# Two float32 chunks of an expert's up projection, computed as 64- and 32-token products

### What does this kernel compute?

```python
N_EXPERTS = 32; TOP_K = 4; EXPERT_BLOCK = 128          # D_MODEL = D_EXPERT = 1024, 512 tokens
def expert_block(args):
    xb, e = args                                       # xb: 128 x 1024
    hu = xb @ w_up[e] + b_up[e]                        # 1024 x 2048 float32 weights
    gate = jnp.minimum(hu[..., ::2], SWIGLU_LIMIT)
    up = jnp.clip(hu[..., 1::2], -SWIGLU_LIMIT, SWIGLU_LIMIT)
    act = (up + 1.0) * gate * jax.nn.sigmoid(SWIGLU_ALPHA * gate)
    return act @ w_down[e] + b_down[e]
```

### What was edited?

Each of the four products of a plain chunk is cut by tokens: into two products of 64 tokens in chunk 0, into four of 32 tokens in chunk 4. Each part writes its own partitions of PSUM, and consecutive parts go to consecutive banks, so that they multiply different columns of the weights. The sums are the same.

```diff
                 if k in UP_WHOLE:
                     pe.wait_ge(up_loaded[k], 16 * (i + 1))
+                    tiles = 2 if k == 0 else 4
+                    rows = B // tiles
                     for a in range(4):
-                        last = mm(ps[:, a, :], x_whole[:, UP_WHOLE.index(k), :], ring[:, k % RING, a * BANK:(a + 1) * BANK],
-                                  start=False, stop=(k == KD - 1))
+                        for t in range(tiles):
+                            bank = (a + t) % 4
+                            last = mm(ps[t * rows:(t + 1) * rows, bank, :], x_whole[:, UP_WHOLE.index(k), t * rows:(t + 1) * rows],
+                                      ring[:, k % RING, bank * BANK:(bank + 1) * BANK], start=False, stop=(k == KD - 1),
+                                      skip_group_check=True)
```

### What did one profiled run look like?

How to read it: one execution, slowest core, us unless ns; L and a number is a source line. 1 busy time by engine, 2 the same in 40 slices (tenths; PEclk the granted TensorE clock), 3 DMA queues, 4 the chain that set the end, 5 groups by cost and what they waited for, 6 DMA issues and landing times.

```text
span 1746.0 us, 20598 instructions
## 1 busy us (share of the span) xinstructions
PE 1637.5 (94%) x6886; PEld 1203.2 (69%) x6886; DVE 1200.4 (69%) x1295; ACT 854.4 (49%) x769; POOL 73.8 (4%) x82
## 2 busy tenths in 40 slices
PE   4989969778999999999999999999999999999967
PEld 3778748655777677777777767767777777777646
DVE  4646683478578767777777776777777777677575
ACT  4334352224455555545555555555555554555444
POOL 0000000010000000000000000000000000000000
PEclk9999979888999999999999999999999999999989
DMA  7321312045888888888888878888888887888651
GB/s 214 100 72 73 126 35 67 25 186 216 323 340 341 321 318 341 336 322 340 331 316 339 339 314 327 337 339 332 344 337 314 336 341 310 330 330 336 259 198 48
DMA packets 109343, 460.66 MB, mean 264 GB/s; under 512 B 20609, under 2 KB 33537, under 8 KB 75969
## 3 DMA queue, kind: packets, MB, share of 16 engines
q1 hardware_dynamic: 92128, 442.40, 65.0%
q0 software_dynamic: 9360, 16.80, 2.7%
q10 hardware_dynamic: 7824, 1.07, 0.5%
HBM read 456.54 MB, written 20.97 MB: 273 GB/s over the span
## 4 chain that ended last, share of the span: by engine, by line
PE 88%; DVE 7%; ACT 2%; DMA 2%; issue 1%; ACTq 1%; POOLq 0%; SPq 0%; DVEq 0%
PE ps L1268 44%; PE ps L1288 13%; PE ps L1313 7%; PE ps L1025 6%; PE ps L1246 3%; PE ps L1172 3%; PE ps L1370 3%; PE ps L1284 2%; PE ps L1240 2%; PE ps L1303 1%; DMA zs<-hn_rows,gather_idx 1%; DVE att_s L1598 1%; DVE xres L1903 1%; ACTq L656 1%; DVE in_lo L1435 1%
## 5 line engine op out<-in xcount | busy, mean ns | idle before, releaser
L1676 DVE TENSOR_TENSOR w_lo<-ring,w_hi 128x2048 fp32r<-128x2048 f32 x192 | 434.4, 2288 | 161.8 <-ACT w_hi L845 161.8
L845 ACT ACTIVATE w_hi<-ring 128x2048 fp32r<-128x2048 f32 x192 | 366.9, 1917 | 293.2 <-PE ps L1268 263.2
L1680 DVE TENSOR_TENSOR w_lo<-ring,w_hi 128x2048 fp32r<-128x2048 f32 x96 | 219.7, 2292 | 142.7 <-ACT w_hi L848 142.7
L848 ACT ACTIVATE w_hi<-ring 128x2048 fp32r<-128x2048 f32 x96 | 183.7, 1916 | 179.4 <-DMA ring<-in_w_down_dram 158.7
L1288 PE MATMUL ps<-ring,vt 128*128 128x512 f32 x512 | 236.2, 604 | 0.0
L1268 PE MATMUL ps<-w_hi,xT_hi 128*128 128x512 f32 x768 | 232.2, 424 | 0.0
L1268 PE MATMUL ps<-w_lo,xT_hi 128*128 128x512 f32 x768 | 205.9, 390 | 0.0
L1268 PE MATMUL ps<-w_hi,xT_lo 128*128 128x512 f32 x768 | 205.6, 389 | 0.0
L1268 PEld LDWEIGHTS ps<-w_hi,xT_hi 128*128 128x128 f32 x768 | 144.4, 188 | 56.2 <-issue 28.5
L1288 PEld LDWEIGHTS ps<-ring,vt 128*128 128x128 f32 x512 | 93.4, 192 | 105.6 <-issue 105.5
L1268 PEld LDWEIGHTS ps<-w_hi,xT_lo 128*128 128x128 f32 x768 | 144.2, 188 | 30.6
(11 more groups left out here) (315 smaller groups left out, 1978.2 us busy)
## 6 DMA issues: line engine op xcount, KB each, us to landing
ring<-in_w_up_dram SPq DMA_DIRECT2D x256, 1024.0 KB, 7.6
ring<-in_w_down_dram SPq DMA_DIRECT2D x128, 1024.0 KB, 10.1
ring<-in_w_in_dram SPq DMA_DIRECT2D x12, 1024.0 KB, 6.7
ring<-y_rows SPq DMA_DIRECT2D x4, 2048.0 KB, 7.8
ring<-in_w_out_dram SPq DMA_DIRECT2D x4, 1024.0 KB, 10.1
ring<-in_w_ple_gate_dram SPq DMA_DIRECT2D x4, 1024.0 KB, 9.7
xres<-in_x_dram SPq DMA_DIRECT2D x4, 512.0 KB, 6.9
hn_rows<-work SPq DMA_DIRECT2D x4, 512.0 KB, 2.6
```

The lines of the kernel that those rows point to most:

```text
L845: nc.scalar.activation(w_hi[b][:], ring[:, chunk % RING, :], ACT.Copy).then_inc(up_hi, 1)
L848: nc.scalar.activation(w_hi[b][:], ring[:, 2 + chunk, :], ACT.Copy).then_inc(down_hi, 1)
L1676: v.tensor_tensor(w_lo[b][:], ring[:, chunk % RING, :], w_hi[b][:], ALU.subtract).then_inc(up_lo, 1)
L1680: v.tensor_tensor(w_lo[b][:], ring[:, 2 + chunk, :], w_hi[b][:], ALU.subtract).then_inc(down_lo, 1)
```

### How fast was the old version?

| | before |
|---|---|
| time, median of 2 runs | 1748.26 us (1745.71 to 1750.81) |
| span of the profiled execution | 1746.0 us |
| TensorE matmul (PE) busy | 1637.5 us, 94% |
| VectorE (DVE) busy | 1200.4 us, 69% |
| ScalarE (ACT) busy | 854.4 us, 49% |
| chain of work that ended last, share of PE | 88% |
| of it, split products (line 1268) | 44% |
| of it, plain products of the up projection (line 1288) | 13% |
| line 1288: matmul records | 512, 236.2 us busy, 604 ns mean |
| up projection loads | 256 of 1024.0 KB |

### What did the forecast say?

TensorE was taken as the bound; 0.2 us more in chunk 0 and 3.9 us in chunk 4 make 4.1 us a block, 131 us over 32 blocks on 1748 us, so 1880 us, range 1735 to 1970 us.

### Did it help?

The kernel now needs 0.9% more time.

| | before | after |
|---|---|---|
| time, median of 2 runs | 1748.26 us (1745.71 to 1750.81) | 1764.19 us (1762.77 to 1765.62) |
| ratio, with its 95% interval | | 1.009 (1.007 to 1.011) |
| span of the profiled execution | 1746.0 us | 1760.8 us |
| records of the plain up products | 512 | 1536 |

The kernel became slower by 0.9%, or 15.9 us. The range of the prediction held the time, but the predicted 1880 us lay 116 us above it. The range held it because it reached down past the 1748 us of the prediction's own rival; that does not speak for the mechanism it took.

A forecast was written before the change was run, and what follows sets the result against it.

The forecast's parts named there:

- the prediction's own rival: Plain chunks: strips run fully abreast, products of four strips take the time of one; 1748 us, chance 0.25 (within 2%).
- TensorE was named as the bound: Between 1000 and 1300 us TensorE is busy for all 300.00 us, DMA at 0.84; added time lands at the end.
- A narrower product was said to be no shorter by itself: Plain chunks: records stay 512 columns, 0.43 us each; the router's 32-wide products take 0.46 us for 512 columns.
- The step that failed: Plain chunks: a product's second record waits for its strip; only the neighbour's first record runs beside it; 131 us over 32 blocks.
- 9 rounds for chunk 0: Chunk 0, 16 records: 9 steps of 0.43 us, 3.9 us, adding 0.2 us a block.
- 17 rounds or 7.3 us for chunk 4: Chunk 4, 32 records: 17 steps of 0.43 us, 7.3 us, adding 3.9 us a block.
- 131 us in all: Both plain chunks: 4.1 us added in a block, 131 us over 32 blocks.
- 0.43 us a record without a gap: Plain chunks before the change: eight records of 512 columns, 3.63 us for chunk 0 and 3.44 us for chunk 4.

### Why was the prediction wrong?

The main cause of the measured outcome: the narrow products of a plain chunk use different strips of TensorE's array (64 or 32 of its 128 columns) and run fully side by side, so a chunk still takes eight rounds of 0.43 us. What is lost is the three added changes between narrow and wide products in each block, 0.51 us together, 16.3 us in 32 blocks. The measured loss was 15.9 us.

- TensorE was named as the bound, so that every microsecond added to it lands at the end. Right: in the kernel after it is still busy for 300.00 of 300 us in the loop, and the block grew by just what TensorE's chain grew.
- A narrower product was said to be no shorter by itself, and the change to remove no arithmetic. Right: records of 512 columns follow each other in a strip every 0.43 us, whether the product is 128, 64 or 32 tokens wide, and so nothing could be won. With neighbours put into the same strip, where they cannot all overlap, the kernel took 1983.76 us.
- The step that failed is that TensorE starts records in program order, so that the second record of a product, waiting for its strip, holds up the next strip. From it came 9 rounds for chunk 0, 17 rounds or 7.3 us for chunk 4, and 131 us in all. Measured were eight rounds in each, 3.58 and 3.57 us: four records of chunk 4 start together in each round. When all products of one strip came first, the next strip came in beside the fifth of eight records, which a strict start in program order rules out. The rival that the prediction named, strips fully abreast at 1748 us, was the right one, with a chance of only 0.25 for an unchanged time.
- The Trainium skill, TensorE: Matmul & The Clock Gate, section Part 3: Packing small matmuls — row/col tiling, has the tiles of one packing start about 4 ns apart and run together. The trace agrees with the running together: in chunk 4 four weight loads begin and end within 0.13 us, every 0.43 us, and the four records of a round start 5 to 9 ns apart, each 0.59 us or more long. The same section has matmuls start and end strictly in program order. Here the measurement differs and decides: with all products of one strip first, a record of the second strip started beside the fifth of the first strip's eight, while three records of products before it in the program had not started.
- A term was missing, the changes of shape. The prediction read the 3.63 us of chunk 0 and the 3.44 us of chunk 4 before alike, as 0.43 us a record without a gap. Eight times 0.43 is 3.44, and the 0.19 us more of chunk 0, which stands behind a bias product of 64 rows, is the size of such a change; that the shape is its reason is likely but not shown by that row alone. Chunk 4 needs one before and one behind its narrow products and paid 0.38 us. Chunk 0 already came from a bias product of another shape, so only the change behind is new; it paid 0.12 us. Two more changes inside chunk 4, with fewer narrow products, took the block from 40.12 to 40.43 us and the kernel to 1771.62 us. Halving the narrow products of chunk 4 with the changes of shape kept left the block at 40.09 us and the kernel at 1760.87 us. So it is the changes that cost, 0.12 to 0.19 us each.
- The Trainium skill, TensorEngine Tiling (Array Packing), section Key Properties, says that a change of the tiling mode drains TensorE. The trace shows a wait at each change, which fits: the first wide load after narrow products comes after 0.84 us without a load, where between products of one shape it is 0.24 to 0.32 us. Whether TensorE is empty at that point no trace here tells. In the kernel after, the row books that wait to VectorE's low part of the weights; with all products of one strip first it is the same 0.84 us with no such releaser, so VectorE is not its cause.
- Different weights for neighbours did not matter: with the same columns of weights and the same bank for all neighbours the kernel took 1763.68 us, beside 1764.19 us.

What stays open: why three waiting records of a strip do not hold up the next one and four do, and whether the limit counts records, products or something else. It stays open too how the 0.12 to 0.19 us of a change divide between the wait for the last products of the old shape and the weights that are loaded later.

### What carries over to other kernels?

Cutting a product that already fills the array into strips that run side by side gave the same number of rounds here and added the changes of shape. Whether it pays where the array was partly empty was not tested. Where strips are used, put neighbours in the program into different strips, and keep all products of one shape together. To see whether strips run abreast, count the weight loads per round in the timeline. The busy time of the line says the same: it was 236.2 us before and 236.3 us after, while the records tripled, and 459.2 us with all products of a strip first.

### What did the runs show of the hardware that was not expected?

- Strips that share the same moving columns and the same PSUM bank, in different partitions, run abreast just as well as strips with different ones: 3.57 us for 32 records in both.
- Overlap across strips reaches past waiting records of the strip ahead: with all eight records of a strip first, chunk 4 took 20 rounds, 8.79 us, and neither 8 nor 29.
- A change of the product's width has a price of its own in both directions, 0.12 to 0.19 us of TensorE's time, although one load of weights of either shape takes 0.11 to 0.19 us.
